# Down projections of a mixture of experts: from plain fp32 matmuls to three passes over high and low parts

### What does this kernel compute?

```python
def hier_moe(x, w_group, b_group, w_expert, b_expert, w1, w3, w2):
    ...                       # routing: one group, two of its four experts, per token
    for gi in range(N_GROUPS):
        hg = jax.nn.silu(jnp.einsum('td,edf->tef', xt, w1[gi])) * jnp.einsum('td,edf->tef', xt, w3[gi])
        hg = hg.astype(jnp.float32) * combine[:, gi, :, None]
        y = y + jnp.einsum('tef,efd->td', hg, w2[gi].astype(jnp.float32))
    return y.reshape(b, l, d).astype(x.dtype)

def reference(x, ...):        # 512 tokens, D = 1024, 16 experts of width 256
    hn = rms_norm(x, norm1_g[i])
    x = x + hybrid_mixer(hn, ...)   # attention, RG-LRU and S5 branches
    hn = rms_norm(x, norm2_g[i])
    x = x + hier_moe(hn, ...)
    return rms_norm(x, final_norm_g)
```

### What does the change do?

The turned hidden rows and w2 are split as well. ScalarE copies the hidden rows and then both halves (k) of w2 to fp32r; these high parts have one buffer. VectorE takes the low part of the hidden rows and of the half k = 0 of w2, GpSimd that of k = 1; w2's low part is written over the raw tile. `outputs` makes three passes instead of one. The waits for w2's load move from TensorE to ScalarE. (`under` names the same memory as the tensor that follows it, as fp32r.)

```diff
-        hT = late[:, 1024:1536].rearrange("p (b k s) -> p b k s", b=2, k=2)
+        hTh, hTl = [late_r[:, a:a + 512].rearrange("p (b k s) -> p b k s", b=2, k=2) for a in (1024, 1536)]
+        w2h = X_r[:, 2048:4096].rearrange("p (k f) -> p k f", k=2)
+        w2l = [r1_r[:, (4 + i) * SLAB:(5 + i) * SLAB].rearrange("p (k f) -> p k f", k=2) for i in range(2)]
...
+            def w2_low(i, h):
+
+                pool.wait_ge(w2_hi, (i + 1) * 2)
+                nc.gpsimd.tensor_tensor(w2l[h][:, 1], w2s[h][:, 1], w2h[:, 1].bitcast(f32), SUB).then_inc(w2_lo_pool, 1)
+
...
                     indices(g + (j + 4), j % 2, (j + 2) % IW)
+                    w2_low(g + (j - 1), (j - 1) % 2)
             for j in range(4):
+                if j:
+                    w2_low(rest + j, j % 2)
                 scatter(rest + j, j % 2, (j + IW - 4) % IW)
...
             def outputs(i, h, second):
-                pe.wait_ge(w2_in[h], (i + (2 - h)) * 8)
+                pe.wait_ge(w2_lo, i + 1)
+                pe.wait_ge(w2_lo_pool, i + 1)
                 pe.wait_ge(hT_ready, i + 1)
...
-                w = w2s[h]
                 for q in range(2):
+                    cols = slice(q * 512, (q + 1) * 512)
+                    bank = banks["big"][2 * h + q][:, :]
                     for k in range(2):
-                        ins = mmul(banks["big"][2 * h + q][:, :], hT[:, h, k, :], w[:, k, q * 512:(q + 1) * 512],
-                                   start=(k == 0), stop=(k == 1))
+                        mmul(bank, hTh[:, h, k, :], w2h[:, k, cols], start=(k == 0), stop=False)
+                        mmul(bank, hTl[:, h, k, :], w2h[:, k, cols], start=False, stop=False)
+                        ins = mmul(bank, hTh[:, h, k, :], w2l[h][:, k, cols], start=False, stop=(k == 1))
                 ins.then_inc(y_full, 1)
...
+            def output_parts(i, h):
+
+                act_e.wait_ge(hT_full, i + 1)
+                fn(hTh[:, h].rearrange("p k s -> p (k s)"), banks["sc"][1][:, 0:2 * P], ACT.Copy).then_inc(hT_hi, 1)
+                act_e.wait_ge(w2_in[h], (i + (2 - h)) * 8)
+                for k in range(2):
+                    fn(w2h[:, k], w2s[h][:, k], ACT.Copy).then_inc(w2_hi, 1)
+
...
                 if not first:
                     rows_done(i - 1, 1 - h)
+                output_parts(i, h)
...
             def hidden_turned(i, h):
                 dve.wait_ge(hT_full, i + 1)
-                nc.vector.tensor_copy(hT[:, h].rearrange("p k s -> p (k s)"), banks["sc"][1][:, 0:2 * P]).then_inc(hT_ready, 1)
+                dve.wait_ge(hT_hi, i + 1)
+                tt(hTl[:, h].rearrange("p k s -> p (k s)"), banks["sc"][1][:, 0:2 * P],
+                   hTh[:, h].rearrange("p k s -> p (k s)").bitcast(f32), SUB).then_inc(hT_ready, 1)
+                dve.wait_ge(w2_hi, i * 2 + 1)
+                tt(w2l[h][:, 0], w2s[h][:, 0], w2h[:, 0].bitcast(f32), SUB).then_inc(w2_lo, 1)
```

More of the change, by code:

```diff
@@ L208, in sb, with under @@
             return ctx.enter_context(nc.sbuf_tensor(name, shape, dt))
+        def under(name, n):
+            with nc.sbuf_tensor(name, [P, n], f32r) as tensor:
+                return tensor
         def sem(name):
@@ L253, in hybrid_block @@
         act = sb("act", [P, 2 * CT * T])
+        late_r = under("late_r", 2048)
         late = sb("late", [P, 2176])
@@ L256, in hybrid_block @@
         xc = sb("xc", [P, CT * T])
+        r1_r = under("r1_r", 6 * SLAB)
         r1 = sb("r1", [P, 6 * SLAB])
+        X_r = under("X_r", 4096)
         X = sb("X", [P, 4 * GP * (NC + 1)])
@@ L397, in hybrid_block @@
         w13_hi, w13_lo, w13_used, idx_in, xg_in = sem("w13_hi"), sem("w13_lo"), sem("w13_used"), [sem("idx_in0"), sem("idx_in1")], [sem("xg_in0"), sem("xg_in1")]
+        w2_hi, w2_lo, w2_lo_pool, hT_hi = sem("w2_hi"), sem("w2_lo"), sem("w2_lo_pool"), sem("hT_hi")
         xg_zero, wge_ready, chosen_ready, x1_half = sem("xg_zero"), sem("wge_ready"), sem("chosen_ready"), sem("x1_half")
@@ L797, in _ @@
                 indices(i + 4, i % 2, (i + 4) % IW)
+                if i:
+                    w2_low(i - 1, (i - 1) % 2)
             with pool.Fori(IW - 2, rest + 2, IW) as g:
```

### Where does the old version spend its time?

One profiled execution on the slowest core, in us unless ns is written; L12 is line 12 of the kernel. 1 busy time (PEld: TensorE's weight loads), 2 busy tenths in 40 slices (PEclk: granted clock), 3 DMA queues, 4 the chain that ended last, 5 costly groups with the idle time before them and its releaser, 6 DMA issues.

```text
span 805.7 us, 10103 instructions
## 1 busy us (share of the span) xinstructions
PE 706.4 (88%) x3458; PEld 476.7 (59%) x3458; DVE 420.0 (52%) x718; ACT 331.3 (41%) x496; POOL 335.0 (42%) x443
## 2 busy tenths in 40 slices
PE   1988899988999999699989999999956999999940
PEld 1865667676656656466767744355555677776620
DVE  2797746694555444362352012311475777777617
ACT  6426668644455531013224310021225566666503
POOL 2482936344777778978840200000051333333000
PEclk9998999999999999899999999999969999999985
DMA  7330231223022033142045391470049899999436
GB/s 230 95 95 28 78 79 28 53 66 93 27 78 79 1 78 83 49 105 78 28 105 131 82 313 57 146 271 27 26 132 290 268 348 338 343 340 333 154 127 257
DMA packets 113824, 111.54 MB, mean 138 GB/s; under 512 B 15707, under 2 KB 101879, under 8 KB 113720
## 3 DMA queue, kind: packets, MB, share of 16 engines
q1 hardware_dynamic: 104384, 99.10, 39.3%
q0 software_dynamic: 6288, 10.31, 4.0%
q10 hardware_dynamic: 3112, 1.61, 0.8%
HBM read 104.49 MB, written 12.66 MB: 145 GB/s over the span
## 4 chain that ended last, share of the span: by engine, by line
PE 64%; POOL 10%; issue 9%; DVE 9%; ACT 4%; POOLq 1%; DMA 1%; ACTq 1%; SPq 0%; DVEq 0%
PE big L834 9%; PE big L1086 7%; PE big L1162 7%; PE big L844 6%; PE big L845 6%; PE big L846 6%; PE tp L814 4%; PE sc L1139 4%; PE sc L1141 4%; PE sc L1140 4%; POOL X L703 3%; POOL X L699 3%; PE big L1021 2%; PE big L904 2%; PE tp L1117 1%
## 5 line engine op out<-in xcount | busy, mean ns | idle before, releaser
L844 PE MATMUL big<-hnh,wh 128*128 128x512 f32 x336 | 138.7, 413 | 5.2 <-DVE wl L469 5.2
L845 PE MATMUL big<-hnl,wh 128*128 128x512 f32 x336 | 133.1, 396 | 0.0
L846 PE MATMUL big<-hnh,wl 128*128 128x512 f32 x336 | 132.9, 395 | 0.0
L844 PEld LDWEIGHTS big<-hnh,wh 128*128 128x128 f32 x336 | 64.6, 192 | 27.7 <-issue 8.0
L469 DVE TENSOR_TENSOR wl<-wraw,wh 128x1024 fp32r<-128x1024 f32 x36 | 53.9, 1503 | 43.8 <-ACT wh L1240 42.6
L845 PEld LDWEIGHTS big<-hnl,wh 128*128 128x128 f32 x336 | 64.7, 193 | 13.5 <-issue 1.0
L846 PEld LDWEIGHTS big<-hnh,wl 128*128 128x128 f32 x336 | 64.3, 191 | 14.2
L1086 PE MATMUL big<-wlate,mix 128*128 128x512 f32 x128 | 57.8, 597 | 1.8 <-DVE mix L1732 1.5
L1162 PE MATMUL big<-r,late 128*128 128x512 f32 x128 | 57.8, 594 | 1.5 <-DVE late L1948 1.3
L834 PE MATMUL big<-act,wplain 128*128 128x512 f32 x128 | 57.6, 593 | 0.0
L1139 PE MATMUL sc<-w13h,xgTh 128*128 128x512 f32 x128 | 52.1, 407 | 6.0 <-DVE xgTl L1977 3.5
(11 more groups left out here) (300 smaller groups left out, 1345.8 us busy)
## 6 DMA issues: line engine op xcount, KB each, us to landing
r<-in_moe_w SPq DMA_DIRECT2D x32, 1024.0 KB, 11.7
wraw<-in_w_in SPq DMA_DIRECT2D x38, 512.0 KB, 4.0
act<-in_moe_w SPq DMA_DIRECT2D x8, 1024.0 KB, 11.5
h<-in_moe_w SPq DMA_DIRECT2D x8, 1024.0 KB, 11.5
wlate<-in_w_out SPq DMA_DIRECT2D x8, 512.0 KB, 4.0
r<-in_x SPq DMA_DIRECT2D x4, 512.0 KB, 6.2
wraw<-in_w_in SPq DMA_DIRECT2D x8, 256.0 KB, 3.6
wplain<-in_w_branch SPq DMA_DIRECT2D x4, 512.0 KB, 4.4
```

The lines of the kernel that those rows point to most:

```text
L844: mmul(bank[:, :], w[0][:, k, :], hnh[:, k, :], start=(k == 0), stop=False)
L845: mmul(bank[:, :], w[0][:, k, :], hnl[:, k, :], start=False, stop=False)
L846: ins = mmul(bank[:, :], w[1][:, k, :], hnh[:, k, :], start=False, stop=(k == KT - 1))
```

### What were the times without the change?

| what | value |
|---|---|
| time, median of 3 runs | 810.77 us (810.36 to 811.2) |
| the profiled execution | 807.39 us, span 805.7 us |
| busy, whole span | PE 88%, DVE 52%, ACT 41%, POOL 42% |
| busy in 640 to 700 us (six rounds, 60.00 us) | PE 60.00, DVE 44.70, ACT 36.55, POOL 20.19; DMA 347 GB/s, clock 1.00 |
| VectorE's low part of an expert's weights, 128x1024 (L1939) | 1223 ns |
| the same subtraction in the input projection (L469) | 1503 ns |
| ScalarE: copy of 128x512 out of PSUM (L1422); SiLU on 128x256 (L1417) | 599 ns; 385 ns |
| output matmuls of a round on the chain of waits | 3.44 us x8 |

### Did it help?

New time over old: 1.0345, so slower.

The changed kernel takes 838.03 us (median of 4 runs, 836.77 to 840.29) against 810.99 us: 1.0345 times the time of before, 95% interval 1.0321 to 1.0369. That is 27 us slower, where 818 us (808 to 828) had been forecast.

The account below looks back on a forecast made before the run. The prediction took ScalarE's and VectorE's work, no longer TensorE, to bound the rounds: 13 rounds at 0.4 us more make 5 us, plus 3.5 us in the last round, about 8 us, giving 818 us (808 to 828).

Parts of the forecast that it names:

- the term for GpSimd beside VectorE: Expert rounds: GpSimd's low part, 2.6 us, runs beside VectorE; the input stage's slower same subtraction hints at 0.2 us more.
- TensorE doesn't stay the bound: Expert rounds: ScalarE's and VectorE's added work sets the round instead of TensorE, put at 10.4 us where it was 10.0.
- the chain over ScalarE and VectorE: Hidden transposes to VectorE's rows, 10.7 us, starting 9.5 us into their round: 20.3 us for two rounds, 10.15 each.
- TensorE's saving of 0.7 us a round: Output matmuls: twelve at 0.23 us replace eight plain fp32 ones, 2.7 us for 3.44, about 9 us over 13 rounds.
- ScalarE's first weight part: Each round: two weight copies of 1.06 us and a small one of 0.4 delay its start from 642.68 to near 644.2.
- ScalarE waits for w2's load: Expert rounds: ScalarE asks for w2 about 11 us after issue, not 16; the load lands in 11.2 us, 16.0 at worst.
- The last round: Before the last output matmuls, copies (2.1) and GpSimd's part (2.6) stand bare: 4.5 us less 0.7, entered as 3.5 more.

### Why was the prediction wrong?

The direction was right, the size was not: +7 us forecast (818 us, 808 to 828), +27 measured, outside the range. A round below is the work on one expert's weights; TensorE starts it with the matmuls by w1 and w3, called hidden.

**The main cause.** GpSimd's new subtraction of a 128x1024 low part, 2.4 us in each round, holds up one of VectorE's subtractions of the same shape: that one takes 2.9 to 4.3 us instead of 1.2. With GpSimd's subtraction given to VectorE the kernel took 816.5 us instead of 838.0: 21.5 of the 27 us. With such a subtraction alone added to the kernel before, on columns that nothing reads, it took 829.1 us instead of 811.7. VectorE's chain (three weight parts, gating, fourth part, rows) sets the start of the next round's hidden matmuls. It grew from 6.9 us to 9.25 in one round and 8.1 in the next (682.20 to 690.34 us), which begins its chain 0.9 us later behind matmuls at the lower clock; the round grew from 10.05 to 12.0 us, 23.4 us over twelve rounds.

**The step that failed** was the term for GpSimd beside VectorE: "hints at 0.2 us more". It measured 2.5 us of VectorE's time a round. It rested on a mean, 1503 ns against 1223 ns for the subtraction of the input projection, taken as the price of running beside GpSimd. That mean mixes instructions that met one of GpSimd with ones that did not, and none of the 36 ran beside one of GpSimd's six subtractions of the same shape: between 34 and 80 us, where those run, VectorE makes none. The subtraction's own rows of before, and what VectorE did beside GpSimd's six, tell more. First the instructions of the line (min, median and max ns), then the timeline of GpSimd and of VectorE from 34 us, all of the kernel before:

```profile
L469 DVE TENSOR_TENSOR wl<-wraw,wh x36: 1210/1227/2447, 17.7 to 448.6; 128x1024 fp32r<-128x1024 f32 x36
L469 POOL TENSOR_TENSOR wl<-wraw,wh x6: 2389/2454/2978, 35.9 to 76.9; 128x1024 fp32r<-128x1024 f32 x6
```

```profile
35.88 2.39 POOL L469 TENSOR_TENSOR wl<-wraw,wh 128x1024 fp32r<-128x1024 f32 x1 [11.26 <-ACT wh L1240]
```

```profile
35.69 0.19 DVE L1574 TENSOR_TENSOR r<-r 128x32 f32<-128x32 f32 x1
35.92 2.40 DVE L1575 TENSOR_TENSOR r<-r 128x32 f32<-128x32 f32 x1
...
38.82 0.19 DVE L1577 TENSOR_TENSOR r<-r 128x32 f32<-128x32 f32 x1
```

A VectorE multiplication of 32 columns with both inputs in SBUF, 0.19 us elsewhere, took 2.40 us, from 35.92 to 38.32, beside a GpSimd subtraction from 35.88 to 38.27. The median of the larger ones, 1227 ns, is the undisturbed time, and the maximum shows what a meeting costs: that one, from 322.19 us, ran beside a shorter GpSimd addition recorded for 1.76 us. So the size of the hold could be read in the trace of before. The Trainium skill, page "SBUF — State Buffer", section "Who interferes with whom", states it as a rule: a VectorE instruction with two SBUF inputs contends with a GpSimd instruction that reads SBUF, not with one that only writes it, as the second input comes through a read interface that the two share. The runs agree: a memset of 1.86 us a round beside the same subtractions left all of them at 1.2 us and the time at 0.9998 times that of before. (That the memset reads nothing is not its only difference: it is another operation, and 0.6 us shorter.) The same section of the Trainium skill says that the order of issue decides which of the two is blocked. Whether that is so here can't be told from the trace: by the records VectorE's stretched subtraction began at 669.11 us, 0.8 us ahead of GpSimd's at 669.90.

**TensorE doesn't stay the bound:** right. Its output matmuls did get shorter, but the chain over ScalarE and VectorE was given as 10.15 us a round; with the whole low part on VectorE and the w2 loads cut it measured 9.94, against 10.05 before, and TensorE still waited for VectorE's rows in nine of the rounds. So of TensorE's saving of 0.7 us a round only 0.1 came through even without GpSimd. One step of that chain was put too late: ScalarE's first weight part was to begin 3.2 us into the round (644.2 against 641.0), because of the copies ahead of it. It began 1.9 and 2.4 us in by turns in that kernel, and 1.7 and 2.4 to 3.0 in the changed one, where hidden itself starts late and the copies begin ahead of it.

**ScalarE waits for w2's load:** right in kind, hidden in the result. In the changed kernel the rounds are so long that the load is there in time: with the loads cut to a sixteenth its round stayed at 12.0 us. With the low part on VectorE, 10.35 us a round, ScalarE waited 9.5 us in all, and cutting the loads took the kernel from 816.5 to 812.2 us (from 1.0063 to 1.0028 times the kernel before).

**The last round:** forecast 3.5 us more, measured 5.0. (By the forecast's own terms, 2.1 and 2.6 less 0.7, it would be 4.0; it also put the two together as 4.5, and 5 + 3.5 is rather 8.5 than 8. These slips are worth about 1 us.) The chain of waits after, at the end:

```profile
796.40 1.90 ACT X_r L1454 x2
...
798.38 2.44 POOL r_r L802
...
801.11 0.77 PE big L1185
801.87 0.43 PE big L1186
...
806.05 0.70 DVE U L1990
```

The copies (1.9) and GpSimd's part (2.4) stand bare, as forecast. But the twelve output matmuls then take 4.9 us, not 2.7: after 5 us without a matmul TensorE's clock is granted at its lower level (0.51 from 801.1 to 805.3 us) and most of them take 0.43 us. The forecast had them at full speed.

**The lower clock** may be part of why such a GpSimd subtraction cost 21.5 us in the changed kernel but 17.4 (11.5 to 20.6) when added alone to the kernel before. There TensorE's waits before hidden were at most 1.6 us and the granted clock stayed at 1.00 from 640 to 780 us; here they reached 2.0 us and from 654 us on every second round began with matmuls of 0.43 us. Whether this makes up the difference was not tested.

### What carries over to other kernels?

GpSimd is no free place for elementwise work beside a busy VectorE: price a GpSimd instruction that reads SBUF as if it ran on VectorE too, at GpSimd's duration (2.4 us here for what VectorE does in 1.2), where it meets VectorE's subtractions with two SBUF inputs, as here. Before such a move, look in the trace for a place where the two already run side by side, and read the maximum of a line, not its mean. Work taken from the engine that bounds a loop is worth nothing where the next chain is as long: here TensorE's 10.0 us stood beside 9.9 us over ScalarE and VectorE, and such a chain has to be added up before the saving is counted.

### What did the runs show of the hardware?

- VectorE's held subtraction ends 1.1 us after GpSimd's: GpSimd's ended at 672.33, 684.31 and 677.89 us in two rounds of the changed kernel and one of the kernel before with the subtraction added, VectorE's at 673.43, 685.40 and 678.98. So nearly all of its 1.2 us of work lies behind GpSimd's, though by the records it had begun before it in two of the three (669.11 against 669.90, 675.30 against 675.44). The loss was 3.1, 2.0 and 2.5 us, at most 0.7 us more than GpSimd's whole 2.43. Spans of GpSimd are rough, so which really began first stays open. The first of these, as the line's instructions from 669.0 to 669.5 us in the changed kernel:

```profile
L1972 DVE TENSOR_TENSOR w13l<-h,w13h x1: 4318/4318/4318, 669.1 to 669.1; 128x1024 fp32r<-128x1024 f32 x1
```

- It does not look like bandwidth that is shared evenly: of the four subtractions of a round one is stretched by 1.7 to 3.1 us and three keep their 1.21 us; GpSimd's keeps its 2.4 us in all rounds but the first (2.93). A VectorE instruction of 32 columns was held for 2.2 us (2.40 instead of 0.19), about as long as one of 1024.
- GpSimd can be the one that loses. In the kernel before its 128x512 addition (L684), 1.29 us at its shortest, was recorded for 2.15 us when it met a weight subtraction of VectorE's (128.14 to 129.81 us):

```profile
128.81 2.15 POOL L684 TENSOR_TENSOR mix<-mix 128x512 f32<-128x512 f32 x1
```

- A wait of TensorE of 2.0 us (ending at 678.50) was followed by about 3.5 us of hidden matmuls at 0.43 us before they ran at 0.23 again; one of 0.8 us (ending at 666.33) was not, and neither was one of 2.0 us that ended at 642.32.
